# A 2-layer decoder trunk on eight cores: two banks of weight columns side by side in the two halves of TensorE's array, and the token-major layout kept through residual, norms, gates and branches

## The chip, the cores and the metric

One Trainium2 chip, 8 cores, one launch. Each core runs the same program on its own 64 tokens (seven cores share the prompt of 256 tokens with some overlap, the last one has the 64 sample tokens), and each streams all weights of the model from HBM. The time is in device microseconds (us) of the slowest core, the median of several runs.

## The reference

```python
for i in range(DEPTH):                                   # DEPTH = 2, D_MODEL = 1024, D_FF = 2816
    f = swiglu(rmsnorm(h, g_f1_pre), w_f1_gate, w_f1_up, w_f1_down)
    h = h + 0.5 * rmsnorm(f, g_f1_post)
    mo, ... = mixer(rmsnorm(h, g_mix_pre), ...)          # z = u @ w_in; three branches, each with a gate
    h = h + rmsnorm(mo, g_mix_post)                      # mo = sum_b(sigmoid(gate_b) * branch_b @ w_b_out) @ w_o
    f = swiglu(rmsnorm(h, g_f2_pre), w_f2_gate, w_f2_up, w_f2_down)
    h = h + 0.5 * rmsnorm(f, g_f2_post)
    gate = sigmoid(rmsnorm(h, g_ple_pre) @ w_ple_gate)
    h = h + rmsnorm((p[i] @ w_ple_proj) * gate, g_ple_post)
return rmsnorm(h, g_final), ...                          # and the last rows of each branch's input
```

All is in f32. The three branches are a causal pooling, a gated convolution of 3 taps and a convolution of 31 taps with a layer norm.

## The kernel before

**The stream.** The weights are cut into blocks of 128 x 512 f32 (128 input features, a *bank* of 512 output columns). Four blocks are a *chunk* of 1024 KB; `plan()` lists all 210 chunks in the order of use. SP issues one DMA a chunk (L328), into `raw` (10 buffers) and, after the wide stage below, also into `more` (6 buffers). It keeps 4 in flight: chunk c is issued when chunk c - 4 has landed (L321) and the buffer's earlier chunk has been used (L325, L327).

**The phases.** `PHASES` orders a layer: f1_up, f1_dn, glu, short, bg, pool, gate1, gate0, out1, gate2, out0, out2, wo, f2_up, f2_dn, proj, pg. The last chunks of the program are f2_dn's, one of proj (`p @ w_ple_proj`) and four of pg (the gate of the last sublayer).

**A bank.** The activations are the stationary operand, 128 features x 64 tokens, a bank's columns stream past. With 64 tokens only half of the array's columns are used, so blocks with even k accumulate in output partitions 0 to 63 and those with odd k in 64 to 127:

```python
half = MAIN * (b.k % 2)                                                        # L375
mm = pe.matmul(acc(b.q, slice(half, half + MAIN)), s, chunk(c, cols), ...)     # L376
```

ACT copies the bank to SBUF and scales the rows by the pre-norm's factor (`evict`, L512). PE turns it to features on partitions and adds the two halves in the same four matmuls, with a 128 x 64 matrix `fold` of two identities (`turn`, L397). Everything behind works with features on partitions: gates (L540, L546), SwiGLU (L668, L671), branch products and sums (L683, L703), the residual `h` (8 tiles of 128 features x 94 tokens), norms.

**A post stage** (after f1_dn, wo, f2_dn, pg) is a chain: both banks evicted and turned, ACT squares them (L587), PE sums the squares over features with a vector of ones (8 matmuls, `stat`, L407), DVE makes the variance (L720), POOL its power -1/2 (`power`, L883), PE spreads it over all partitions (L420), DVE scales (L767), adds to `h` (L770) and makes the next input `xb` (L729); ACT squares `h` (L574) and PE sums that too. `keep_warm` (L415) puts matmuls without use between the steps: 4, 4 and 10. After pg, a product comes first (L687), and `last_norm` repeats the norm and writes the output (L786, L791; SP's L330).

```python
dve.tensor_tensor(fq[:, s, 0:t], fm(q), gain, ALU.mult)                        # L755
scaled.append(step(dve.tensor_tensor(fq..., over_tiles(spread(t), DT // 2)...  # L767
dve.tensor_tensor(h[:, s, tokens(t)], h..., fq[:, s, 0:t], ALU.add)            # L770
```

**The wide stage.** Layer 0 starts with 94 tokens (30 of history) up to pool, and with weights split in two parts of reduced precision: ACT rounds a chunk (`w_hi`, L494), DVE takes the rest (`w_lo`, L649), PE does three matmuls a block (L382 to L384). It covers the first 45 chunks, but for bg's two; PE, ACT and DVE are busy there.

The trace lists each f32 matmul twice, so the four blocks of a chunk are x8.

## Time and profile before

| what | value |
|---|---|
| runs | 697.96, 698.08, 700.46 us; median 698.08 |
| the profiled execution | 699.62 us; span of its slowest core 698.0 |
| spans of the eight cores | 695.2 to 698.0 us |
| PE, DVE, ACT, POOL busy | 88%, 30%, 28%, 11% of the span |
| read from HBM | 223.14 MB a core, 322 GB/s over the span |
| fold matmuls (L397) | 656 listed, 92.1 us |

Busy shares are of the whole span; the DMA share is the mean over a core's 16 DMA engines. PE's busy time counts matmuls that overlap once. The granted clock of TensorE is given as a share of 2.4 GHz.

### The profile page before, as it was taken

The numbers are of one execution on the slowest core, as the hardware profiler recorded it, in microseconds if no ns is written. First come the engines' busy times: TensorE is split into PE (matmuls) and PEld (weight loads), VectorE is DVE, ScalarE is ACT, GpSimd is POOL, SyncE is SP. The second block draws the span as 40 slices with busy tenths as digits, with TensorE's granted clock in tenths as the row PEclk, the third lists the DMA queues.
The fourth block names the chain that finished last, engine by engine and source line by source line (L and its number), as shares of the span: only waits on it lengthen the run. The fifth ranks groups of instructions, "written<-read, shape, count | busy, mean of one in ns | idle before, by whom it ended". The sixth has DMA issues, their size and how long they took to land.

```text
span 698.0 us, 9741 instructions; the slowest of 8 cores (695.2 to 698.0 us)
## 1 busy us (share of the span) xinstructions
PE 616.8 (88%) x3207; PEld 336.0 (48%) x3207; DVE 208.8 (30%) x380; ACT 198.3 (28%) x288; POOL 75.1 (11%) x104
## 2 busy tenths in 40 slices
PE   2999979899999999967999976799789999777697
PEld 1656656766455644423564432354343564333165
DVE  3788967665621101100121100012601111000012
ACT  3777856364322121101221210113221112110021
POOL 0100000205830000000000000006830000000000
PEclk9999998788999999999999999998989999999999
DMA  8999999999999999999999999999999999999940
GB/s 256 340 339 344 334 322 348 344 336 339 332 328 336 341 347 344 333 336 340 344 333 340 341 333 342 344 337 337 341 333 328 336 340 339 342 332 337 345 147 16
DMA packets 32624, 225.58 MB, mean 323 GB/s; under 512 B 4544, under 2 KB 4672, under 8 KB 5696
## 3 DMA queue, kind: packets, MB, share of 16 engines
q1 hardware_dynamic: 32288, 223.41, 94.9%
q10 hardware_dynamic: 288, 1.54, 0.5%
q8 instruction: 28, 0.46, 0.2%
q14 instruction: 20, 0.16, 0.1%
HBM read 223.14 MB, written 1.80 MB: 322 GB/s over the span
## 4 chain that ended last, share of the span: by engine, by line
DMA 83%; PE 14%; issue 1%; ACT 0%; DVE 0%; SPq 0%; POOL 0%; DVEq 0%; ACTq 0%; POOLq 0%
DMA raw<-in_stream 47%; DMA more<-in_stream 36%; PE ps L382 3%; PE ps L376 2%; PE ps L384 2%; PE ps L383 2%; PE ps L407 1%; PE ps L415 1%; PE ps L397 1%; DVE w_lo L649 0%; PE ps L399 0%; ACT w_hi L494 0%; PE ps L420 0%; POOL rms L883 0%; SPq L321 0%
## 5 line engine op out<-in xcount | busy, mean ns | idle before, releaser
L376 PE MATMUL ps<-raw,xb 128*64 128x512 f32 x576 | 143.2, 638 | 5.2 <-DMA raw<-in_stream 5.1
L512 ACT ACTIVATE z<-ps,rms 128x512 f32<-128x512 f32 (+1 forms) x72 | 49.2, 684 | 229.4 <-PE ps L376 207.8
L649 DVE TENSOR_TENSOR w_lo<-raw,w_hi 128x2048 fp32r<-128x2048 f32 (+2 forms) x72 | 102.3, 1433 | 34.9 <-ACT w_hi L494 34.5
L397 PEld LDWEIGHTS ps<-fold,z 128*128 128x128 f32 x656 | 81.9, 197 | 59.5 <-issue 59.2
L494 ACT ACTIVATE w_hi<-raw 128x2048 fp32r<-128x2048 f32 (+1 forms) x44 | 82.4, 1876 | 50.4 <-DMA raw<-in_stream 38.2
L397 PE MATMUL ps<-fold,z 128*128 128x64 f32 x656 | 92.1, 286 | 0.4
L376 PE MATMUL ps<-more,xb 128*64 128x512 f32 x320 | 76.1, 607 | 10.7 <-DMA more<-in_stream 10.6
L376 PEld LDWEIGHTS ps<-raw,xb 128*64 128x64 f32 x576 | 40.5, 144 | 76.2 <-issue 73.9
L883 POOL TENSOR_TENSOR rms<-var,minus_half 64x1 f32<-64x1 f32 (+2 forms) x20 | 14.7, 738 | 563.4 <-DVE var L720 563.4
L382 PE MATMUL ps<-w_hi,xa 128*94 128x512 f32 x128 | 54.8, 428 | 14.5 <-DVE w_lo L649 14.4
L668 DVE TENSOR_TENSOR gs<-ps,sig 128x128 f32<-128x128 f32 (+1 forms) x44 | 13.5, 307 | 168.5 <-ACT sig L524 167.7
L376 PE MATMUL ps<-raw,mid_main 128*64 128x512 f32 x160 | 40.7, 624 | 21.3 <-DMA raw<-in_stream 21.2
L383 PE MATMUL ps<-w_hi,xa 128*94 128x512 f32 x128 | 53.5, 418 | 0.0
L512 ACT ACTIVATE z<-ps 128x512 f32<-128x512 f32 (+1 forms) x28 | 16.3, 593 | 130.9 <-PE ps L376 107.3
L384 PE MATMUL ps<-w_lo,xa 128*94 128x512 f32 x128 | 53.4, 417 | 0.0
L376 PEld LDWEIGHTS ps<-more,xb 128*64 128x64 f32 x320 | 21.7, 137 | 48.7 <-issue 47.7
L910 POOL TENSOR_TENSOR prod<-cseg,pars 128x496 f32<-128x496 f32 x32 | 37.1, 1188 | 10.5 <-DVE cc L799 10.0
L415 PE MATMUL ps<-ident 128*128 128x128 f32 x280 | 37.7, 284 | 0.0
L755 DVE TENSOR_TENSOR fq<-ps,pars 128x256 f32<-128x256 f32 (+1 forms) x12 | 5.2, 444 | 106.6 <-ACT sq L587 106.6
L376 PE MATMUL ps<-more,mid_main 128*64 128x512 f32 x104 | 25.4, 601 | 13.2 <-DMA more<-in_stream 13.2
L376 PEld LDWEIGHTS ps<-raw,mid_main 128*64 128x64 f32 x160 | 12.9, 140 | 46.1 <-issue 45.6
L382 PEld LDWEIGHTS ps<-w_hi,xa 128*94 128x94 f32 x128 | 22.1, 173 | 26.0 <-issue 17.6
(107 smaller groups left out, 481.6 us busy)
## 6 DMA issues: line engine op xcount, KB each, us to landing
raw<-in_stream SPq DMA_DIRECT2D x150, 1024.0 KB, 12.3
more<-in_stream SPq DMA_DIRECT2D x60, 1024.0 KB, 12.2
hist<-in_hist SPq DMA_DIRECT2D x2, 752.0 KB, 14.2
out_states<-hist ACTq DMA_DIRECT2D x2, 752.0 KB, 11.1
pw<-in_pool_w SPq DMA_DIRECT2D x2, 256.0 KB, 14.3
h<-in_x SPq DMA_DIRECT2D x1, 376.0 KB, 3.1
pars<-in_par SPq DMA_DIRECT2D x1, 348.5 KB, 5.3
out_y<-fq SPq DMA_DIRECT2D x1, 256.0 KB, 3.0
```

What stands on the lines that cost most here:

```text
L376: mm = pe.matmul(acc(b.q, slice(half, half + MAIN)), s, chunk(c, cols), start=b.k < 2, stop=b.k >= j.kt - 2, skip_group_check=True)
L382: pe.matmul(out, s[:, 0:WIDE], hi, start=b.start, stop=False, skip_group_check=True)
L383: pe.matmul(out, s[:, WIDE:2 * WIDE], hi, start=False, stop=False, skip_group_check=True)
L384: mm = pe.matmul(out, s[:, 0:WIDE], lo, start=False, stop=b.stop, skip_group_check=True)
L397: mm = pe.matmul(fm(q)[:, k, :], z[:, q % 2, features], fold[:, :], start=True, stop=True)
L415: pe.matmul(acc(q, slice(0, P), slice(0, P)), ident[:, :], ident[:, :], start=True, stop=True, skip_group_check=True)
L494: act.activation(w_hi[:, s % HOLD, cols], chunk(c, cols), ACT.Copy).then_inc(hi_ready, 2 // parts)
L512: act.activation(z[rows, q % 2, :], acc(q, rows), ACT.Copy, scale=scale).then_inc(z_ready, 1)
L649: dve.tensor_tensor(w_lo[:, s % HOLD, cols], chunk(SPLIT[s], cols), w_hi[:, s % HOLD, cols].bitcast(F32), ALU.subtract).then_inc(lo_ready, ...
L668: a = step(dve.tensor_tensor(g, fm(q)[:, 0:2, :], sig[:, n % 2, :, 0:t], ALU.mult))
L883: pool.tensor_tensor(rms[0:rows, r:r + 1], var[0:rows, r:r + 1], minus_half[0:rows, :], ALU.pow).then_inc(rms_ready, 1)
L910: pool.tensor_tensor(prod[:, n % 2, :].rearrange("p (s r k) -> p s r k", r=SLEN, k=CK), src, w, ALU.mult).then_inc(prod_ready, 1)
```

## The change

The columns of *two* banks now share the array: a job is a pair of banks, tile 0 goes to output partitions 0 to 63, tile 1 to 64 to 127, for the same k, and nothing has to be folded. Half of the features then lie on the lower partitions and half on the upper, with tokens on partitions, and most of the work stays in this layout of 128 x 512:

- the residual `ht`, sums of squares (ACT squares and accumulates along the row into `ss`; PE adds the two halves with one matmul, `row_stat`), post norms, gates (one ACT operation from PSUM), and the branch products and sums;
- only the input `xb` of the next product and the branch sum `xm` are turned, with four 128 x 128 transposes each (`to_features`), in two parts;
- SwiGLU, glu, short, pool and bg are still evicted and turned, two banks at once;
- the post gains, which now vary along the row, come as 16 rows of 512 values in one more DMA (`rows`) and are spread over the partitions by PE (`spread_gain`), in spare time, into three buffers;
- `h` is turned once to tokens in layer 0, behind the first chunks of the mixer (`h_to_tokens` on PE, `take_h` on ACT);
- proj stands ahead of f2_dn instead of behind it, bg and pool of layer 1 form one pair, and there are three buffers (`NFM`) for turned banks instead of four. The wide stage keeps its form. The number of chunks is the same, and the output is written with one row of 512 values a partition.

The core of the diff:

```diff
 BANK = 512
-PHASES = [("f1_up", 2 * DFF // BANK, DT), ("f1_dn", D // BANK, FT),
-          ("glu", 2, DT), ("short", 2, DT), ("bg", 1, DT), ("pool", 1, DT),
-          ("gate1", 2, DT), ("gate0", 2, DT), ("out1", 2, WT), ("gate2", 2, DT), ("out0", 2, WT), ("out2", 2, WT),
-          ("wo", 2, DT), ("f2_up", 2 * DFF // BANK, DT), ("f2_dn", D // BANK, FT), ("proj", 2, PT), ("pg", 2, DT)]
+UPS = -(-DFF // BANK)
...
+WIDE_FIRST = [("f1_up", 2 * DFF // BANK, DT), ("f1_dn", D // BANK, FT), ("glu", 2, DT), ("short", 2, DT), ("bg", 1, DT),
+              ("pool", 1, DT)]
+PAIR_FIRST = [("f1_up", UPS, DT), ("f1_dn", 1, FT), ("glu", 1, DT), ("short", 1, DT), ("plbg", 1, DT)]
+REST = [("gate1", 1, DT), ("gate0", 1, DT), ("out1", 1, WT), ("gate2", 1, DT), ("out0", 1, WT), ("out2", 1, WT),
+        ("wo", 1, DT), ("f2_up", UPS, DT), ("proj", 1, PT), ("f2_dn", 1, FT), ("pg", 1, DT)]
...
+BY_PARTS = (0, 4, 1, 5, 2, 6, 3, 7)
...
+                order = [(i, k, tile) for i in range(count) for k in ks for tile in ((0, 1) if kinds[i] == "pair" else (None,))]
...
-        NACC, NFM, STATB = 3, 4, 7
+        NACC, NFM, TURNB, STATB = 3, 3, 6, 7
...
+            sp.dma_start(rows[0:2 * GAINS, :], rows_dram).then_inc(rows_in, 16)
...
-            sp.wait_ge(y_ready_out, 2)
-            sp.dma_start(y, fq[:, :, 0:MAIN]).then_inc(stored, 16)
+            sp.wait_ge(y_ready_out, 1)
+            sp.dma_start(y, fg[:, :]).then_inc(stored, 16)
...
+                    if j.kind == "pair":
+                        out = acc(b.q, slice(MAIN * b.tile, MAIN * (b.tile + 1)))
+                        mm = pe.matmul(out, s, chunk(c, cols), start=b.start, stop=b.stop, skip_group_check=True)
                         continue
...
+                    if j.kind == "fold":
+                        mm = pe.matmul(fm(q)[:, k, :], z[:, n % 2, features], fold[:, 0:MAIN], start=True, stop=True)
+                    elif j.kind == "wide":
+                        mm = pe.transpose(fm(q)[:, k, :], z[0:t, n % 2, features], ident[0:t, 0:t])
                     else:
-                        mm = pe.transpose(fm(q)[:, k, :], z[0:t, q % 2, features], ident[0:t, 0:t])
+                        mm = pe.transpose(fm(q)[:, k, :], z[:, n % 2, features], ident[:, :])
                 mm.then_inc(turned, 1)
...
+            def row_stat(r, ready, count):
+
+                pe.wait_ge(ready, count)
+                pe.matmul(ps[:, STATB, 2 * r:2 * r + 2], fold[:, :],
+                          ss[:, r:r + 1].broadcast_to([P, 2]), start=True, stop=True, skip_group_check=True).then_inc(stat_full, 1)
...
+            def to_features(use, src, ready, first):
+
+                if USE[use]:
+                    pe.wait_ge(*bank_taken(USE[use] - 1))
+                for part in range(2):
+                    pe.wait_ge(ready, first + part + 1)
+                    for k in range(2 * part, 2 * part + 2):
+                        mm = pe.transpose(ps[:, TURNB, k * P:(k + 1) * P], src[:, k * P:(k + 1) * P], ident[:, :])
+                mm.then_inc(bank_full, 1)
...
+            def h_to_tokens():
+                pe.wait_ge(h_ready, 2)
+                if USE["h0",]:
+                    pe.wait_ge(*bank_taken(USE["h0",] - 1))
+                for k in range(4):
+                    for half in range(2):
+                        out = ps[MAIN * half:MAIN * (half + 1), TURNB, k * P:(k + 1) * P]
+                        mm = pe.matmul(out, h[:, 4 * half + k, HALO:WIDE], ident[:, :], start=True, stop=True, skip_group_check=True)
+                mm.then_inc(bank_full, 1)
...
             def post(L, n):
-                r, t = RMS[L, f"post{n}"], post_width(L, n)
-                q = Q[L, POSTS[n], 1] + 1
+                q = min(len(JOBS), Q[L, POSTS[n], 0] + 1)
                 keep_warm(q, WARM["squares"])
-                stat(r, 0, t, squared, squares(L, n) - 2)
+                row_stat(RMS[L, f"post{n}"], ss_post, NARROW[L, n] + 1)
                 keep_warm(q, WARM["rms"])
-                spread_out(r, t)
-                if n != 2:
-                    keep_warm(q, WARM["x"])
+                if (L, n) != (DEPTH - 1, 3):
+                    to_features(("x", *NEXT[L, n]), ht, ht_ready, 2 * NARROW[L, n])
...
+            def gate(q):
+
+                j, n = JOBS[q], GATED[q]
...
+                at = 0 if j.ph == "pg" else BRANCHES.index(int(j.ph[4]))
...
+                act.activation(gt[:, at % 2, :], acc(q, slice(0, P)), ACT.Sigmoid, scale=scale).then_inc(gate_ready, 1)
...
+            def sum_squares(src, r, signal):
+                act.activation(unread, src, ACT.Square, accum_out=ss[:, r:r + 1]).then_inc(signal, 1)
...
             def post(L, n, c):
-                t = post_width(L, n)
-                act.wait_ge(stat_full, RMS[L, f"post{n}"])
-                for i, s in enumerate(HALVES):
-                    if n < 3:
-                        q = Q[L, POSTS[n], i]
-                        act.wait_ge(turned, q + 1)
-                        src = fm(q)
-                    else:
-                        act.wait_ge(fq_ready, 2 * L + i + 1)
-                        src = fq[:, s, 0:t]
-                    act.activation(sq[:, s, 0:t], src, ACT.Square).then_inc(squared, 1)
+                q = Q[L, POSTS[n], 0]
+                if n == 3:
+                    gate(q)
+                    act.wait_ge(ple_ready, L + 1)
+                    sum_squares(part[:, :], RMS[L, f"post{n}"], ss_post)
+                else:
+                    act.wait_ge(chunk_done, c + 1)
+                    sum_squares(acc(q, slice(0, P)), RMS[L, f"post{n}"], ss_post)
                 hi_ahead(c)
-                square_h(L, n)
+                act.wait_ge(ht_ready, 2 * NARROW[L, n] + 2)
+                nxt_l, nxt_n = NEXT[L, n]
+                sum_squares(ht[:, :], RMS[nxt_l, f"pre{nxt_n}"], ss_pre)
+
+            def take_h():
...
+                    act.wait_ge(bank_full, USE["h0",] + 1)
+                    act.activation(ht[:, 2 * part * P:2 * (part + 1) * P], ps[:, TURNB, 2 * part * P:2 * (part + 1) * P],
...
+            def branch(q):
...
+                at = BRANCHES.index(int(j.ph[3]))
+                dve.wait_ge(*acc_used(Q[j.L, f"gate{BRANCHES[at]}", 0]))
+                dve.wait_ge(chunk_done, j.end + 1)
+                out, g = acc(q, slice(0, P)), gt[:, at % 2, :]
+                if at == 0:
...
+            def post(L, n, c):
+                r, e = RMS[L, f"post{n}"], NARROW[L, n]
+                q = Q[L, POSTS[n], 0]
+                if n == 3:
+                    dve.wait_ge(*acc_used(q))
+                    dve.tensor_tensor(part[:, :], acc(Q[L, "proj", 0], slice(0, P)), gt[:, 0, :], ALU.mult).then_inc(ple_ready, 1)
+                    dve.wait_ge(ple_ready, L + 1)
+                    dve.wait_ge(gain_ready, e + 1)
+                    made = step(dve.tensor_tensor(fg[:, :], part[:, :], gain[:, e % GBUF, :], ALU.mult))
+                else:
+                    dve.wait_ge(ss_post, e + 1)
+                    dve.wait_ge(gain_ready, e + 1)
+                    dve.tensor_tensor(fg[:, :], acc(q, slice(0, P)), gain[:, e % GBUF, :], ALU.mult).then_inc(post_taken, 1)
+                variance(r, P, D, 4.0 if n in (0, 2) else 1.0)
+                if n < 3:
+                    dve.wait_ge(*acc_used(q))
+                else:
+                    after(made)
...
+                dve.wait_ge(rms_ready, r + 1)
+                for k in range(2):
+                    s = slice(k * BANK // 2, (k + 1) * BANK // 2)
+                    dve.scalar_tensor_tensor(ht[:, s], fg[:, s], rms[:, r:r + 1], ht[:, s], ALU.mult, ALU.add).then_inc(ht_ready, 1)
...
+                nxt_l, nxt_n = NEXT[L, n]
+                for k in range(2):
+                    gains = over_tokens(PRE[nxt_n], nxt_l, 0, DT, MAIN).rearrange("p (h s) t -> p s h t", h=2)[:, 2 * k:2 * k + 2, :, :]
+                    dve.wait_ge(bank_full, USE["x", nxt_l, nxt_n] + 1)
+                    dve.tensor_tensor(two_halves(xb[:, :, :], 2 * k, 2 * k + 2), turn_bank(2 * k, 2 * k + 2), gains, ALU.mult).then_inc(xn_ready, 1)
...
             def last_norm():
                 r = RMS[DEPTH, "pre0"]
...
+                dve.wait_ge(ht_ready, 2 * len(NARROW))
+                dve.wait_ge(gain_ready, GAINS)
+                g = step(dve.tensor_tensor(part[:, :], ht[:, :], gain[:, (GAINS - 1) % GBUF, :], ALU.mult))
+                variance(r, P, D)
+                after(g)
+                dve.wait_ge(rms_ready, r + 1)
+                dve.tensor_scalar(fg[:, :], part[:, :], rms[:, r:r + 1], None, ALU.mult).then_inc(y_ready_out, 1)
```

**Order on PE, from the end of f2_dn in layer 1 to the end of the program.** `mid_main` is f2_dn's input, `p_raw` proj's, `xb` pg's; `ps<-ident` are keep-warm matmuls. Before:

```order
L376 MATMUL ps<-more,mid_main 64x512 x24
L397 MATMUL ps<-fold,z 128x64 x8
L415 MATMUL ps<-ident 128x128 x4
L407 MATMUL ps<-ones,sq 64x2 x8
L415 MATMUL ps<-ident 128x128 x4
L420 MATMUL ps<-ident,rms 128x64
L376 MATMUL ps<-raw,p_raw 64x512 x4
L407 MATMUL ps<-ones,sq 128x2 x8
L376 MATMUL ps<-raw,xb 64x512 x8
L397 MATMUL ps<-fold,z 128x64 x8
L376 MATMUL ps<-raw,xb 64x512 x8
L397 MATMUL ps<-fold,z 128x64 x8
```

Now, to the program's end:

```order
L514 MATMUL ps<-raw,mid_main 64x512 x4
L561 MATMUL ps<-ident 128x128 x4
L554 MATMUL ps<-ss,fold 128x2
L561 MATMUL ps<-ident 128x128 x4
L570 MATMUL ps<-ident,ht 128x128 x4
L514 MATMUL ps<-raw,xb 64x512 x4
L554 MATMUL ps<-ss,fold 128x2
L514 MATMUL ps<-raw,xb 64x512 x12
L561 MATMUL ps<-ident 128x128 x4
L554 MATMUL ps<-ss,fold 128x2
L561 MATMUL ps<-ident 128x128 x4
L554 MATMUL ps<-ss,fold 128x2
```

The folds, the sums of 8 and proj's blocks are gone from this place, four transposes have come, and pg's 16 blocks stand together but for one sum.

**Order on DVE, behind pg.** `gt` is the gate, `m` and proj's bank its partner. Before:

```order
L687 TENSOR_TENSOR fq<-m,gt 128x4x64 x2
L757 TENSOR_TENSOR fq<-fq,pars 128x4x64 x2
L720 TENSOR_SCALAR var<-ps 64x1
L767 TENSOR_TENSOR fq<-fq,ps 128x4x64 x2
L770 TENSOR_TENSOR h<-h,fq 128x4x64 x2
L786 TENSOR_TENSOR fq<-h,pars 128x4x64 x2
L720 TENSOR_SCALAR var<-ps 64x1
L791 TENSOR_TENSOR fq<-fq,ps 128x4x64 x2
```

Now:

```order
L974 TENSOR_TENSOR part<-ps,gt 128x512
L977 TENSOR_TENSOR fg<-part,gain 128x512
L930 TENSOR_SCALAR var<-ps 128x1
L992 SCALAR_TENSOR_TENSOR ht<-fg,rms,ht 128x256 x2
L1008 TENSOR_TENSOR part<-ht,gain 128x512
L930 TENSOR_SCALAR var<-ps 128x1
L1012 TENSOR_SCALAR fg<-part,rms 128x512
```

Scaling and addition have become one operation, which reads the factor from SBUF, so nothing is spread by PE in between.

**Order on ACT in the wide stage, where the residual is turned.** `w_hi` is the rounding of a chunk. Now (before, the row of `ht` is missing and the rest is the same):

```order
L762 ACTIVATE sq<-h 128x4x94
L763 ACTIVATE sq<-h 128x4x64
L680 ACTIVATE w_hi<-raw 128x2048
L785 ACTIVATE ht<-ps 128x256 x2
L680 ACTIVATE w_hi<-raw 128x2048
L700 ACTIVATE z<-ps,rms 94x512
```

Two evictions stand between the roundings of two chunks.

## Rows read from the trace of the kernel before

**Rows 1.** Page: span, DMA share in 40 slices, chain that ended last by engine.
```profile
span 698.0 us, 9741 instructions; the slowest of 8 cores (695.2 to 698.0 us)
...
DMA  8999999999999999999999999999999999999940
...
DMA 83%; PE 14%; issue 1%; ACT 0%; DVE 0%; SPq 0%; POOL 0%; DVEq 0%; ACTq 0%; POOLq 0%
```
**Rows 2.** Stretches: engines' busy us (instructions), granted clock, DMA share, GB/s.
```profile
640.00:660.00 20.00, 12.38 (x52) 3.53 (x48) 0.00 (x0) 0.39 (x1) 0.00 (x0) 1.00 1.01 342
...
696.00:697.40 1.40, 0.00 (x0) 0.00 (x0) 0.00 (x0) 0.00 (x0) 0.00 (x0) 0.99 0.80 187
```
**Rows 3.** Timeline of SP: start, us, DMA issue; last chunk and output.
```profile
663.40 0.33 SPq L328 DMA_DIRECT2D raw<-in_stream  x1
...
694.72 0.62 SPq L330 DMA_DIRECT2D out_y<-fq  x1
```
**Rows 4.** DMA issues from 655 to 680 us: count, size, median us to landing.
```profile
raw<-in_stream SPq DMA_DIRECT2D x3, 1024.0 KB, 11.8
```
**Rows 5.** Timeline, end of f2_dn to pg: start, us, instruction, [idle before].
```profile
660.86 1.94 PE L376 MATMUL ps<-more,mid_main 128*64 128x512 f32 x8 [1.40 <-DMA more<-in_stream]
...
662.95 0.60 ACT L512 ACTIVATE z<-ps 128x512 f32<-128x512 f32 x1 [2.74 <-PE ps L376]
...
667.04 0.15 DVE L720 TENSOR_SCALAR var<-ps 64x1 f32<-64x1 f32 x1 [1.07 <-PE ps L407]
667.33 0.54 POOL L883 TENSOR_TENSOR rms<-var,minus_half 64x1 f32<-64x1 f32 x1 [97.05 <-DVE var L720]
...
668.36 1.94 PE L376 MATMUL ps<-raw,p_raw 128*64 128x512 f32 x8
...
672.24 5.35 PE L376 MATMUL ps<-raw,xb 128*64 128x512 f32 x16
```
**Rows 6.** Timeline, second bank of pg to the output.
```profile
679.45 3.65 PE L376 MATMUL ps<-raw,xb 128*64 128x512 f32 x16
...
683.32 0.69 ACT L512 ACTIVATE z<-ps,rms 128x512 f32<-128x512 f32 x1 [3.32 <-PE ps L376]
...
684.24 0.38 ACT L546 ACTIVATE gt<-ps 128x256 f32<-128x256 f32 x1 [0.23 <-PE ps L397]
684.72 0.43 DVE L687 TENSOR_TENSOR fq<-m,gt 128x256 f32<-128x256 f32 x1 [12.14 <-ACT gt L546]
...
685.17 1.11 PE L415 MATMUL ps<-ident 128*128 128x128 f32 x8
...
693.88 0.75 DVE L791 TENSOR_TENSOR fq<-fq,ps 128x256 f32<-128x256 f32 x2 [1.24 <-PE ps L420]
```
**Rows 7.** Groups by shape, ACT and DVE: count, busy us, mean ns, idle before.
```profile
L512 ACT ACTIVATE z<-ps 128x512 f32<-128x512 f32 x26 | 15.3, 595 | 130.9 <-PE ps L376 107.3 <-PE ps L397 23.6
...
L620 ACT ACTIVATE hist<-sseg 128x64 f32<-128x64 f32 x2 | 0.5, 255 | 0.0
...
L649 DVE TENSOR_TENSOR w_lo<-raw,w_hi 128x512 fp32r<-128x512 f32 x30 | 20.7, 699 | 11.0 <-ACT w_hi L494 10.7 <-issue 0.2
...
L755 DVE TENSOR_TENSOR fq<-ps,pars 128x256 f32<-128x256 f32 x10 | 4.2, 425 | 106.6 <-ACT sq L587 106.6
...
L744 DVE COPY xb<-fq 128x512 f32<-128x512 f32 x1 | 0.4, 416 | 0.0
```
**Rows 8.** Stretches of pg's two banks, matmuls of L376 alone: PE, PEld, clock, DMA, GB/s.
```profile
672.20:677.60 5.40, 5.35 (x16) 1.46 (x16) 0.68 0.04 15
679.40:683.10 3.70, 3.65 (x16) 1.06 (x16) 1.00 0.00 0
```
**Rows 9.** Waits of SP's queue from 160 to 176 us: total, times, longest.
```profile
SPq L327 <- PE ps L376: 5.8, 2, 4.2
```
**Rows 10.** Stretches around that wait, all engines (columns as in rows 2).
```profile
165.00:168.00 3.00, 3.00 (x15) 0.93 (x12) 3.00 (x2) 0.94 (x1) 0.00 (x0) 0.81 0.99 311
168.00:172.00 4.00, 4.00 (x19) 2.89 (x18) 2.97 (x6) 1.58 (x4) 2.81 (x4) 0.81 0.98 332
```

More of the change, by code:

```diff
@@ L77, in plan @@
+            first, last = {}, {}
+            for i, k, tile in order:
+                first.setdefault(i, k)
+                last[i] = k
+            for i, k, tile in order:
                 beg.setdefault(i, len(chunks))
                 end[i] = len(chunks)
-                if len(row) == BLOCKS:
-                    chunks.append(row)
-                    row = []
-            last = max(end.values())
-            for i in range(banks):
-                steps = [end[i] + 1, end[i] + 2, end[i] + 3]
-                if ph in DUE:
-                    steps = [min(n, last + DUE[ph]) for n in steps]
-                wide = L == 0 and ph in WIDE_PHASES
-                jobs.append(Job(L, ph, i, kt, wide, beg[i], end[i], *steps))
+                add(Block(len(jobs) + i, k, tile, k == first[i], k == last[i]))
@@ L133 @@
 SLOTS = slots()
-FINE = (0, JOBS[Q[DEPTH - 1, "f2_dn", 1]].end)
+FINE = (0,)
 EVENTS = [(0, "pre0")]
@@ L505, in evict @@
[L505 to L512 removed]
+                scale = rms_of(j) if j.ph in SCALED else 1.0
```

650 lines of the change are left out of this document (380 added, 270 removed).

## The prediction

> **What bounds the kernel now.** I read the page first, then the stages by time, then the two ends of the stream. The span is 698.0 us, the DMA engines are at 9 tenths or more in all slices but the first and the last two, and the chain that ended last is 83% DMA [rows 1]. Between 640 and 660 us the DMA share is 1.01 at 342 GB/s while PE is busy 12.38 us of 20 [rows 2]. So up to the end of the stream only bytes count: a chunk of 1024 KB takes 1,048,576 B / 342 GB/s = 3.07 us, PE needs 1.94 us for it [rows 5], and whatever the change saves on PE, ACT or DVE there is worth nothing.
>
> What is not covered is the tail. SP issues the last chunk at 663.40 [rows 3]; such an issue takes 11.8 us to land [rows 4], so the stream ends at 675.2. The span ends at 698.0: 22.8 us later, a chain of small steps. That is where the change can pay. Two anchors in it: PE ends the last chunk of f2_dn at 660.86 + 1.94 = 662.80 and starts pg at 672.24, 9.44 us later [rows 5]; it ends pg at 679.45 + 3.65 = 683.10, and 14.9 us follow to the end of the span [rows 6].
>
> **The change, part by part.** *Stream.* The number of chunks stays 210 and their size the same; the gain rows add 16 x 2 KB = 32 KB ahead of chunk 0, at 342 GB/s 0.1 us. SP issues it in between two issues while pars is still moving. I charge 0.1 us (0 to 0.5).
>
> *Turned banks.* The fold matmuls of most banks, the two-part evictions, the doubled squares and their 8-step sums leave PE, ACT and DVE. All but the last few lie beside DMA that runs at full share [rows 2]: nothing. If that cover went, PE would have 3.07 - 1.94 = 1.1 us of slack a chunk still.
>
> *Layer 0, wide stage.* Here PE is late already: SP waited once 4.2 us for it [rows 9], yet the DMA share was 0.99 and 0.98 just then [rows 10], since earlier chunks were still in flight. The change adds 8 matmuls that turn h and, on ACT, two evictions of 128x256 between the roundings of two chunks. 8 keep-warm matmuls of 128x128 would be 2 x 1.11 us by the row of four [rows 6], and the two halves may overlap, so 1.1 to 2.2 us later on PE. Whether it shows depends on the cover that is left, which no row gives; I take 0 (the row with the wait shows no gap), upper end 3 us, kept as a rival.
>
> *Order of proj.* proj moves ahead of f2_dn. Its 1.94 us on PE [rows 5] and its turning leave the tail, but f2_dn now ends one chunk later: its last chunk is the one whose landing releases SP's issue at 663.40 [rows 3] (four are in flight). PE ends f2_dn at 663.40 + 1.94 = 665.3 instead of 662.8: a loss of 2.5 us that belongs to the sum.
>
> *From f2_dn to pg.* Now one chain: ACT squares the bank in PSUM and sums along the row; DVE scales it by the gain; the sum over halves is one matmul, hidden beside DVE; variance; power; DVE adds to ht in two halves; PE turns; DVE scales to xb. Durations: ACT 128x512 from PSUM 0.595 as a plain copy [rows 7]; accumulating is not shown, at least that, at most one small ACT operation more (0.255 [rows 7]); I take 0.70. DVE 128x512: 0.699 [rows 7]. Variance 0.15, power 0.54 [rows 5]. Two DVE operations of 128x256 in a row 0.75, keep-warm matmuls 1.11/8 = 0.14 a listed pass [rows 6], so two transposes 0.3 (0.2 to 0.6), and one DVE operation of 128x256 0.425 [rows 7]. A hand-over between engines is 0.10 to 0.22 (662.80 to ACT 662.95; variance end 667.19 to POOL 667.33 [rows 5]; PE 683.10 to ACT 683.32, ACT 684.62 to DVE 684.72 [rows 6]); I take 0.15 and count seven. Sum: 0.70 + 0.70 + 0.15 + 0.54 + 0.75 + 0.30 + 0.43 + 7 x 0.15 = 4.6 us against 9.44. pg starts at 665.3 + 4.6 = 669.9.
>
> *pg.* No fold between its banks any more, and no proj to turn. Two chunks take 3.65 us at a granted clock of 1.00 [rows 8], so four take 7.3, and the row sum inside 0.28. That ends at 677.5; the last chunk lands at 675.2 and needs 1.94, 677.1, so PE holds it, barely. But the first pg bank of before took 5.35 us: its granted clock was 0.68 on the mean, partly the lower level of 1.2 GHz, right after the post stage with its waits [rows 8]. The post stage of after has fewer matmuls to bridge it (no sums of 8, no fold, no proj). So I charge the slowest core the same 5.35 - 3.65 = 1.7 us: pg ends at 679.2 instead of 683.1.
>
> *From pg to the end.* ACT's gate, from PSUM, 0.22 + 0.69 [rows 6]; DVE product 0.15 + 0.70; then four keep-warm matmuls stand on PE ahead of the row sum and wait for that product: 0.15 + 1.11, more than ACT's square beside it; row sum 0.28; variance 0.30 with hand-over; power 0.69; two additions 0.90; square of ht 0.85; sum 0.43; variance 0.30; power 0.69; last scaling 0.15 + 0.42 (a 128x512 copy 0.416 [rows 7]; 0.3 to 0.7). That is 8.0 us. Then output: before, from the end of the last DVE step (693.88 + 0.75 [rows 6]) to the end 3.4 us. In it 256 KB moved in 1.4 us at 187 GB/s [rows 2], in pieces of 64 values; now a partition's row is one piece. At the stream's 342 GB/s it is 0.77 us, a gain of 0.6 (0 to 0.6): 2.8. Sum 10.8 us against 14.9.
>
> *Sum.* 679.2 + 10.8 + 0.1 = 690.1 against a span of 698.0: 7.9 us less. The profiled execution took 699.62 us, 1.54 above the median 698.08; I take the 7.9 us off the median: **690.2 us**.
>
> *A rule against it.* In the DMA-bound stretch PE works 12.38 us of 20, waits for each chunk, and its granted clock stays 1.00 [rows 2], though f2_dn has no fold matmuls inside it. The Trainium skill (TensorE: Matmul & The Clock Gate, section HAM oscillation — how this bites in real kernels) says that an array that waits for DMA after every batch of matmuls falls back to half rate each time and pays for it in every batch. By that rule taking the folds out is harmful, and the whole stream would run at the lower level, as in (d) below; by the row it costs nothing until the tail. I go by the row.
>
> **The rivals.** (a) *Full clock in pg on every core*: without the 1.7 us, **688.5**. For it: the second bank of before had 1.00 [rows 8], and pg now starts 2.3 us sooner; against: the slowest core had the drop, and the slowest of eight counts.
>
> (b) *pg wholly at the lower clock*: each chunk doubles from 1.83 to 3.65, so 7.3 us in place of 1.7: **695.8**, within 0.5% of before. Against: 5.35 us is not 7.3 for the first bank, and the second recovered [rows 8].
>
> (c) *The wide stage stalls DMA*: the 4.2 us wait [rows 9] grows by 2 to 4, and what the chunks in flight don't cover is lost: 2 to 4 us, **692 to 694**. Against: share 0.98 to 0.99 there [rows 10].
>
> (d) *Slower: PE becomes the bound of the stream because its clock stays low.* Place: all chunks behind the wide stage, some 155. Price: a chunk at half clock takes 3.65 + 0.1 = 3.75 us against 3.07, 0.68 lost each. The ring's 16 buffers less the 4 in flight cover 12 x 3.07 = 37 us, that is 54 chunks; 12 more eat the gain of 7.9, so from 66 such chunks on it is slower, and with all 155 it costs (155 - 54) x 0.68 = 69 us: **about 760**. For it: the folds stood between the chunks of most phases and are gone. Against: 1.00 between 640 and 660 [rows 2]. The same price would follow if the two halves' matmuls did not overlap, but before they alternated halves too (by the parity of k).
>
> (e) *The tail is no shorter than it looks*: the row sums on ACT cost 0.25 more each on a path with three of them, and the 19 hand-overs up to the 0.22 that a row shows, or twice what I took: 1.5 to 4 us, **692 to 694**, still faster.
>
> **How the numbers follow.** The forecast has 0.48, (a) 0.26, (b) 0.06, (c) 0.08, (d) 0.04, (e) 0.08. A measurement of this kernel can tell some 0.5% from no change: faster means below 694.6. Forecast, (a), (c) and (e) lie there, less their upper edges: 0.87; same 0.08, (b) and those edges; slower 0.05, (d) and what else could stall the stream. The unknown prices together reach from 0.5 us below to 2.3 above. From (a) less 2 us, which also takes in a span that varies, to the upper end of (c) and (e): 686.5 to 694.0.
>
> **What would show it.** Right: chunks still 3.1 us apart, no longer a wait of SP than before outside the wide stage; f2_dn ends near 665 and pg starts 4 to 5.5 us later; pg without a gap and ending near 678 to 679, some cores with a granted clock at the lower level in it; 10 to 11 us from there to the end, with two powers in between and a shorter output. Wrong: SP waiting for PE over 4.2 us with DMA share below 0.9 in the wide stage; PE without waits for DMA behind it; or a chain behind pg of over 13 us.

## The result and the profile after

The changed kernel takes 691.46 us (median of 8 runs, 690.78 to 692.61), the kernel before on the same chip 699.95 us: a ratio of 0.9875, 95% interval 0.9842 to 0.9908. The forecast was 690.2 us in a range of 686.5 to 694.0; that is 7.9 us less than before, and 8.5 us less were measured. The profiled execution took 691.11 us; spans of its cores are 684.6 to 689.6 us, and the slowest is core 3 (before, core 0).

The page after, first its span, then PE's busy time, the DMA share in 40 slices, the packets, the chain that ended last, and the issue of the output:

```profile
span 689.6 us, 7596 instructions; the slowest of 8 cores (684.6 to 689.6 us)
...
PE 535.3 (78%) x2429; PEld 250.3 (36%) x2429; DVE 198.4 (29%) x314; ACT 158.5 (23%) x213; POOL 73.3 (11%) x105
...
DMA  8999999999999999999999999999999999999990
...
DMA packets 31750, 225.47 MB, mean 327 GB/s; under 512 B 3536, under 2 KB 3664, under 8 KB 4832
...
DMA 65%; PE 28%; DVE 2%; issue 1%; ACT 1%; SPq 0%; POOL 0%; POOLq 0%; DVEq 0%; ACTq 0%
...
out_y<-fg SPq DMA_DIRECT2D x1, 256.0 KB, 2.0
```

PE's busy share fell from 88% to 78%, and the DMA line has the same nines as [rows 1]; the slice of 4 tenths near its end has become one of 9, since less of the span is left behind the last landing. SP's waits between 150 and 176 us (total, times, longest) are those of [rows 9], 0.3 us longer:

```profile
SPq L451 <- PE ps L503: 6.1, 2, 4.5
```

So the stream did not change and the tail did. Timeline from the end of f2_dn to pg, to be held against [rows 5]:

```profile
664.64 1.94 PE L514 MATMUL ps<-raw,mid_main 128*64 128x512 f32 x8 [1.78 <-DMA raw<-in_stream]
666.51 1.16 PE L561 MATMUL ps<-ident 128*128 128x128 f32 x8
666.68 0.60 ACT L766 ACTIVATE xm<-ps 128x512 f32<-128x512 f32 x1 [30.07 <-PE ps L514]
667.17 0.20 ACT L766 ACTIVATION_READ_ACCUMULATOR xm<-ps 128x1 f32 x1
...
667.54 0.69 DVE L981 TENSOR_TENSOR fg<-ps,gain 128x512 f32<-128x512 f32 x1 [30.15 <-ACT xm L766]
667.72 1.14 PE L561 MATMUL ps<-ident 128*128 128x128 f32 x8
...
668.44 0.55 POOL L1105 TENSOR_TENSOR rms<-var,minus_half 128x1 f32<-128x1 f32 x1 [99.87 <-DVE var L930]
669.09 0.88 DVE L992 SCALAR_TENSOR_TENSOR ht<-fg,rms,ht 128x256 f32<-128x256 f32 x2 [0.80 <-POOL rms L1105]
669.72 0.81 PE L570 MATMUL ps<-ident,ht 128*128 128x128 f32 x4 [0.86 <-DVE ht L992]
...
670.63 0.76 DVE L1000 TENSOR_TENSOR xb<-ps,pars 128x256 f32<-128x256 f32 x2 [0.67 <-PE ps L570]
671.20 1.94 PE L514 MATMUL ps<-raw,xb 128*64 128x512 f32 x8 [0.68 <-DVE xb L1000]
...
673.38 5.37 PE L514 MATMUL ps<-raw,xb 128*64 128x512 f32 x24
```

f2_dn ends at 664.64 + 1.94 = 666.58, pg starts at 671.20 and ends at 678.75. Its two stretches show the clock at the upper level of 2.4 GHz (the columns are as in [rows 8]); the first bank of before stood at 0.68 there:

```profile
671.20:673.20 2.00, 1.94 (x8) 0.55 (x8) 1.00 0.15 61
673.30:678.80 5.50, 5.37 (x24) 1.63 (x24) 1.00 0.02 10
```

Behind pg the chain is the one of the prediction. Timeline, to be held against [rows 6]:

```profile
679.25 0.69 ACT L714 ACTIVATE gt<-ps,rms 128x512 f32<-128x512 f32 x1 [8.46 <-PE ps L514]
680.04 0.69 DVE L974 TENSOR_TENSOR part<-ps,gt 128x512 f32<-128x512 f32 x1 [6.32 <-ACT gt L714]
...
680.88 1.13 PE L561 MATMUL ps<-ident 128*128 128x128 f32 x8 [2.13 <-DVE part L974]
...
681.85 0.28 PE L554 MATMUL ps<-ss,fold 128*128 128x2 f32 x2
...
683.19 0.88 DVE L992 SCALAR_TENSOR_TENSOR ht<-fg,rms,ht 128x256 f32<-128x256 f32 x2 [0.80 <-POOL rms L1105]
...
686.66 0.49 DVE L1012 TENSOR_SCALAR fg<-part,rms 128x512 f32<-128x512 f32 x1 [0.80 <-POOL rms L1105]
687.22 0.35 SPq L454 DMA_DIRECT2D out_y<-fg  x1
```

**Where the 8.4 us of span came from** (slowest core after less slowest core before): f2_dn ends 3.8 us later (666.58, 662.79), the way to pg is 4.8 us shorter (4.62, 9.44), pg with what stands in it 3.3 us (7.55, 10.86), the way from there to the end 4.1 us (10.81, 14.9).

### The profile page after: what moved, and what is told of

Its sections match the earlier page's. It is cut to its first block, busy times and chain, and to the rows that moved or that the text cites. A ratio compares the mean times of both kernels' runs of the same rounds, so it can differ in the third digit from the quotient of the medians.

```text
span 689.6 us, 7596 instructions; the slowest of 8 cores (684.6 to 689.6 us)
## 1 busy us (share of the span) xinstructions
PE 535.3 (78%) x2429; PEld 250.3 (36%) x2429; DVE 198.4 (29%) x314; ACT 158.5 (23%) x213; POOL 73.3 (11%) x105
## 4 chain that ended last, share of the span: by engine, by line
DMA 65%; PE 28%; DVE 2%; issue 1%; ACT 1%; SPq 0%; POOL 0%; POOLq 0%; DVEq 0%; ACTq 0%
DMA raw<-in_stream 51%; DMA more<-in_stream 14%; PE ps L514 9%; PE ps L519 5%; PE ps L521 5%; PE ps L520 5%; DVE w_lo L867 1%; PE ps L536 1%; ACT w_hi L680 1%; PE ps L547 1%; PE ps L503 1%; PE ps L591 1%; POOL rms L1105 0%; PE ps L570 0%; PE ps L561 0%
## 5 line engine op out<-in xcount | busy, mean ns | idle before, releaser
L514 PE MATMUL ps<-raw,xb 128*64 128x512 f32 x528 | 130.3, 620 | 40.5 <-DMA raw<-in_stream 36.5
L514 PE MATMUL ps<-more,xb 128*64 128x512 f32 x304 | 72.4, 600 | 24.5 <-DMA more<-in_stream 20.4
L1105 POOL TENSOR_TENSOR rms<-var,minus_half 128x1 f32<-128x1 f32 (+2 forms) x20 | 12.8, 642 | 556.2 <-DVE var L930 556.2
L519 PE MATMUL ps<-w_hi,xa 128*94 128x512 f32 x128 | 56.5, 441 | 14.3 <-DVE w_lo L867 14.3
L886 DVE TENSOR_TENSOR gs<-ps,sig 128x256 f32<-128x256 f32 (+2 forms) x29 | 11.1, 384 | 186.1 <-ACT sig L728 185.3
L520 PE MATMUL ps<-w_hi,xa 128*94 128x512 f32 x128 | 55.1, 431 | 0.0
L700 ACT ACTIVATE z<-ps,rms 128x512 f32<-128x512 f32 (+2 forms) x38 | 25.2, 664 | 108.0 <-PE ps L514 81.5
L981 DVE TENSOR_TENSOR fg<-ps,gain 128x512 f32<-128x512 f32 x5 | 3.5, 692 | 113.8 <-ACT xm L766 113.8
L728 ACT ACTIVATE sig<-ps 128x256 f32<-128x256 f32 (+2 forms) x35 | 12.0, 343 | 88.6 <-PE ps L538 88.2
L521 PEld LDWEIGHTS ps<-w_lo,xa 128*94 128x94 f32 x128 | 23.2, 181 | 10.3 <-issue 0.3
L1020 DVE TENSOR_REDUCE cc<-prod 128x16 f32<-128x496 f32 x32 | 21.0, 667 | 19.6 <-POOL prod L1132 19.6
## 6 DMA issues: line engine op xcount, KB each, us to landing
pw<-in_pool_w SPq DMA_DIRECT2D x2, 256.0 KB, 14.9
```

The lines of the kernel that those rows point to most:

```text
L514: mm = pe.matmul(out, s, chunk(c, cols), start=b.start, stop=b.stop, skip_group_check=True)
L519: pe.matmul(out, s[:, 0:WIDE], hi, start=b.start, stop=False, skip_group_check=True)
L520: pe.matmul(out, s[:, WIDE:2 * WIDE], hi, start=False, stop=False, skip_group_check=True)
L521: mm = pe.matmul(out, s[:, 0:WIDE], lo, start=False, stop=b.stop, skip_group_check=True)
L700: act.activation(z[rows, n % 2, cols], acc(q, rows, cols), ACT.Copy, scale=scale).then_inc(z_ready, 1)
L728: act.activation(parts(sig, q), src, f).then_inc(sig_ready, 1)
```

## The experiments

Times differ between chips (the kernel before took 699.95 to 703.7 us in the comparisons below), so each version is given by its ratio to the kernel before in the same comparison. Five points are open: whether the work taken from the stream was worth something after all, how much delay the wide stage covers, what kept the clock up in pg, what the reorder of proj did, and the shape of the output.

### Fold work put back into the stream

```diff
+ if b.start and b.tile == 1 and not (j.L == DEPTH - 1 and j.ph in ("proj", "f2_dn", "pg")):
+     for _ in range(3):
+         for t in range(2):
+             o = (n - 1 + t) * BANK
+             pe.matmul(acc(b.q, slice(MAIN * t, MAIN * (t + 1))), s, chunk(c, slice(o, o + BANK)), start=True, stop=False, ...)
```

> The changed kernel with three more pairs of 64x512 matmuls, results overwritten, in each of the paired jobs but the last proj, f2_dn and pg: about 2.9 us a job, some 100 us of PE busy time in all, as much as the fold matmuls that the change took away (92 us listed), spread over the stream. Theory: the stream is bound by DMA and PE had 1.1 us of slack a chunk, so that the work saved there was worth nothing: time within 0.5 us of the changed kernel's. Rival: PE's relief in the stream is what shortened it, and the time goes back to within 2 us of the kernel before.

Ratio 0.9837 (0.9810 to 0.9865), span 689.4 us. PE's row on its page:

```profile
PE 637.1 (92%) x2861; PEld 294.9 (43%) x2861; DVE 199.3 (29%) x314; ACT 158.4 (23%) x213; POOL 75.4 (11%) x105
```

101.8 us more PE work than the changed kernel, and no time (the change itself has 0.9842 on the same chip, in the last comparison below): the rival falls. So the 81.5 us of PE busy time that the change saved (616.8 against 535.3 us) were worth nothing where they lay beside DMA at full share.

### A delay in the wide stage

```diff
+ if c == H0_AT + 1 and b.start:
+     for _ in range(40):
+         pe.matmul(out, s[:, 0:WIDE], hi, start=True, stop=False, skip_group_check=True)
```

> The changed kernel with 40 more first matmuls of a wide block in chunk 46 of the order, layer 0's mixer, where PE is late and SP has waited for it: some 10 us more PE work in one place, results overwritten. Theory of the prediction (rival c): the DMA in flight covers part of a wait of SP there, and what is over that shows one for one. SP's longest wait grows from 4.5 us to some 14 us, the three chunks still in flight cover at most 9 us in all, so the DMA share falls below 0.9 in that place and the span becomes 4 to 8 us longer than the changed kernel's. Rival: the stream has slack there or catches up later, since buffers come free sooner in the paired phases: the wait grows, the last chunk lands as before, and the time stays within 1 us of the changed kernel's.

Ratio 0.9963 (0.9931 to 0.9994): about 0.9 to 1.2% above the changed kernel's two ratios, 6 to 9 us. On core 3 the added matmuls take 9.54 us, and the windows behind them (columns as in [rows 2]) show what DMA lost:

```profile
155.00:160.00 5.00, 5.00 (x26) 3.49 (x25) 0.88 (x1) 2.00 (x2) 0.00 (x0) 1.00 0.89 310
160.00:165.00 5.00, 5.00 (x24) 3.47 (x23) 4.13 (x4) 4.53 (x4) 0.00 (x0) 1.00 0.50 129
165.00:170.00 5.00, 5.00 (x26) 3.52 (x25) 2.56 (x2) 3.20 (x5) 0.74 (x1) 1.00 0.95 280
170.00:175.00 5.00, 5.00 (x27) 2.30 (x25) 3.23 (x3) 3.61 (x4) 4.09 (x3) 1.00 0.73 246
175.00:180.00 5.00, 5.00 (x26) 3.26 (x23) 4.47 (x5) 1.34 (x4) 1.22 (x2) 1.00 0.89 256
```

The missing shares add up to (0.11 + 0.50 + 0.05 + 0.27 + 0.11) x 5 = 5.2 us; in the first profile of the change the shares in these windows are 0.94 to 1.01. The theory holds: what is over the cover shows in the time. One detail was wrong: SP's longest wait is not the one for PE (6.0 us), it is 7.8 us for DVE's `w_lo`, which was late behind PE. By core 3 the cover in the wide stage is some 3 to 4 us (9.5 us added; 5.2 us of DMA lost, and the last chunk landed at 682.0 instead of 675.5 us). That is an estimate: the two profiles come from different chips, and in the second profile of the change, which is from the same chip as this run, the last chunk of f2_dn reaches PE anywhere from 659.9 to 664.0 us on the six cores that had no stall. With 0.3 us more of waiting the change stayed inside this cover in its first profile. In its second it did not, as the comparison of the three orders shows.

### Without the keep-warm matmuls

```diff
-                keep_warm(q, WARM["squares"])
                 row_stat(RMS[L, f"post{n}"], ss_post, NARROW[L, n] + 1)
-                keep_warm(q, WARM["rms"])
```

> The changed kernel without the keep-warm matmuls in the post stages of the paired part (4 ahead of the row sum, 4 behind it, at each post). Clock theory: they are what keeps TensorE's granted clock at 1.00 through the 4.6 us chain between f2_dn and pg, so that the 1.7 us that the prediction charged did not occur. Without them the granted clock at the start of pg falls below 1.00 on the slowest core, and pg takes 1.7 to 7 us more than 7.55 us. Rival: the clock in pg does not hang on those matmuls but on the stream of f2_dn's ahead of it; pg stays at 7.5 us at 1.00, and the time is the same or shorter by what the four matmuls ahead of the last row sums cost on the path, 0.2 to 0.4 us a post in the tail.

Ratio 0.9866 (0.9846 to 0.9887), which cannot be told from the changed kernel's. The profile can: pg takes 9.06 to 10.76 us on the eight cores instead of 7.55 (8.82 on core 1 of the change, which waits for its last chunk), and its first quarter 3.45 to 3.68 us on every core instead of 1.94. Windows of pg on core 0:

```profile
667.00:670.70 3.70, 3.65 (x8) 0.79 (x8) 0.50 0.42 159
671.10:676.60 5.50, 5.47 (x24) 1.70 (x24) 0.98 0.01 3
```

The clock theory holds: without these matmuls PE idles 0.93, 1.86 and 0.68 us between the steps of the chain (core 0), and the clock is at the lower level of 1.2 GHz at the start of pg on all eight cores. The 8 keep-warm matmuls of the post stage prevent it on all cores or most (a second profile of the changed kernel, below, has two cores where they don't). The tail from pg to the end is the same (10.7 to 10.9 us), so the rival's saving there did not show.

Idle time is not the whole of it. In the kernel before, PE has no gap of over 0.1 us between f2_dn and pg; ahead of pg stand the sums with a vector of ones, on core 0

```profile
670.39 1.92 PE L407 MATMUL ps<-ones,sq 128*128 128x2 f32 x16
```

and pg's first bank is at 0.68 there all the same [rows 8], and as slow on three more of the eight cores. What brought the clock down on these four is not shown.

### The kernel before with proj ahead of f2_dn

```diff
-  ("f2_dn", D // BANK, FT), ("proj", 2, PT), ("pg", 2, DT)]
+  ("proj", 2, PT), ("f2_dn", D // BANK, FT), ("pg", 2, DT)]
```

> The kernel before, with one thing of the change alone: proj ahead of f2_dn. Theory: f2_dn's last chunk lands one step of 3.1 us later, so f2_dn ends near 666 instead of 662.8; the chain from there to pg loses proj's 1.94 us and is 7.3 to 7.6 us instead of 9.44; the turning of proj leaves the place between pg's banks. Sum: 0 to 1.5 us faster than before, which the measurement can hardly tell from no change (ratio 0.998 to 1.000): the gain of 8 us is not the reorder's but that of the shorter chains. Rival: the reorder is most of the gain: 4 us or more faster than before, 695 or less.

Ratio 1.0053 (1.0031 to 1.0075): *slower*, which neither theory had. The chain is as expected (on core 0 from 665.80 to 673.26, 7.46 us). What was left out is the clock. PE on core 0:

```profile
673.26 3.23 PE L376 MATMUL ps<-raw,xb 128*64 128x512 f32 x8 [2.08 <-DVE xb L729]
676.41 2.29 PE L407 MATMUL ps<-ones,sq 128*128 128x2 f32 x16
678.64 5.37 PE L376 MATMUL ps<-raw,xb 128*64 128x512 f32 x24
```

PE idles 2.08 us where proj stood, and pg starts at the lower level on all eight cores (its first quarter takes 2.96 to 3.68 us instead of 1.94; in the kernel before four cores had a slow first bank). It takes 10.6 to 10.8 us on three of them and 13.4 to 15.8 us on the others, where the lower level lasted longer or a clock of 0.81 came behind it.

### The same with the gap filled

```diff
-                if n != 2:
-                    keep_warm(q, WARM["x"])
+                keep_warm(q, WARM["x"] if n != 2 else 6)
```

> The kernel before with proj ahead of f2_dn, and 6 keep-warm matmuls where proj's blocks stood, behind the spreading of the factor in f2_dn's post stage (1.7 us of PE work in a gap of 2.1 us). With proj ahead alone the granted clock was 0.50 at the start of pg on all eight cores, against four of eight in the kernel before, and pg took 10.7 to 15.8 us instead of 9.2 to 10.9. Clock theory: the idle PE of 2.1 us ahead of pg is what brought the clock down; with the gap filled it is 1.00 at the start of pg on most cores, pg takes 8.9 to 9.3 us there, and the time is 2 to 5 us below the one with proj ahead alone, 0.5 to 1.5 us below before (ratio 0.998 to 1.000). Rival: the clock falls for another cause (the stretches with low PE work in f2_dn ahead): then 0.50 on all cores as without, and a ratio of 1.005.

Ratio 1.0011 (0.9987 to 1.0036). Core 3, PE ahead of pg and in it:

```profile
671.20 1.60 PE L415 MATMUL ps<-ident 128*128 128x128 f32 x12
673.36 1.94 PE L376 MATMUL ps<-raw,xb 128*64 128x512 f32 x8 [0.55 <-DVE xb L728]
675.22 1.95 PE L407 MATMUL ps<-ones,sq 128*128 128x2 f32 x16
677.10 5.37 PE L376 MATMUL ps<-raw,xb 128*64 128x512 f32 x24
```

By the two ratios, which come from different comparisons and whose intervals just overlap, six useless matmuls give back most of what the reorder cost. The profile is clearer: on no core did pg start at 0.50, which the rival had on all. But only on cores 2 and 3 did it take 9.1 us, as was expected of most; on the other six 11.0 to 12.3, at 0.81 and, on five of them, with a stretch of 0.50 that came later, inside pg. What brought that one is not shown. Both runs say the same of the reorder: without the shorter chain it is worth nothing or less.

### The change with proj behind f2_dn again

```diff
-        ... ("proj", 1, PT), ("f2_dn", 1, FT), ("pg", 1, DT)]
+        ... ("f2_dn", 1, FT), ("proj", 1, PT), ("pg", 1, DT)]
```

> The changed kernel, but with proj's chunk behind f2_dn again, as it was before the change. Theory: moving proj ahead was no gain by itself, it only trades 3.1 us of landing time for work that would lie beside the wait for pg's last chunk. f2_dn's last chunk then lands one step of 3.1 us sooner, f2_dn ends about 3 us sooner on PE, the chain of 4.6 us from there to pg starts 3 us sooner, proj's 1.94 us lie inside it, and pg is no longer held by the chain but by the landing of the last chunk (675.5 us on the slowest core) plus its own 1.94: pg ends near 677.4 instead of 678.75. Expected 0.5 to 1.5 us faster than the changed kernel, 690 against 691.5, a ratio to the kernel before of about 0.986. Rival: the reorder is a good part of the gain, since proj's chunk stands on PE in the chain (1.94 us and its wait for the chunk): then pg starts later than 671 us in spite of f2_dn's earlier end and the time is 1 to 3 us above the changed kernel's.

Ratio 0.9816 (0.9791 to 0.9840). Slowest core, PE from the end of f2_dn:

```profile
661.40 1.94 PE L514 MATMUL ps<-more,mid_main 128*64 128x512 f32 x8 [1.48 <-DMA more<-in_stream]
...
667.21 1.94 PE L514 MATMUL ps<-raw,p_raw 128*64 128x512 f32 x8
...
673.73 1.94 PE L514 MATMUL ps<-raw,xb 128*64 128x512 f32 x8 [0.64 <-DMA raw<-in_stream]
...
676.10 1.94 PE L514 MATMUL ps<-raw,xb 128*64 128x512 f32 x8 [0.43 <-DMA raw<-in_stream]
```

f2_dn ends 3.2 us sooner than in the change, proj fits in behind the chain, and pg waits for its chunks again: on all eight cores it ends 2.0 to 2.1 us behind the last landing, in the change up to 3.25 us behind it. The tail is 10.7 us. The ratio is lower than expected (0.986); how much of that is the order, the last comparison below tells better.

### proj last

```diff
+        ... ("f2_dn", 1, FT), ("pg", 1, DT), ("proj", 1, PT)]
...
                     dve.wait_ge(*acc_used(q))
+                    dve.wait_ge(chunk_done, c + 1)
                     dve.tensor_tensor(part[:, :], acc(Q[L, "proj", 0], slice(0, P)), gt[:, 0, :], ALU.mult)...
```

> The changed kernel with proj's chunk behind pg as the last of the program, the product waiting for proj and not for the gate. Theory, from the kernel with proj behind f2_dn, where pg waits for landings and the tail is 10.7 us from the end of the last matmul of pg: the chunk that lands last no longer has a gate behind it, for ACT takes the gate (0.5 us to its start, 0.69 of its own, 0.1 to DVE) while proj's chunk lands. From the end of proj's matmuls to the end of the span 9.4 to 9.7 us in place of 10.7; the last landing and 2.05 us of PE behind it as they are. 1.0 to 1.4 us faster than with proj behind f2_dn, 1.5 to 3 us faster than the changed kernel. Rival: pg now starts straight behind the chain with nothing of proj ahead of it, its clock falls, and it ends later than the last landing: then no gain.

Ratio 0.9797 (0.9772 to 0.9822). ACT's gate now runs while the last chunk lands (core 3):

```profile
675.47 0.69 ACT L714 ACTIVATE gt<-ps,rms 128x512 f32<-128x512 f32 x1 [8.48 <-PE ps L514]
675.66 1.94 PE L514 MATMUL ps<-raw,p_raw 128*64 128x512 f32 x8 [0.70 <-DMA raw<-in_stream]
...
677.70 0.69 DVE L975 TENSOR_TENSOR part<-ps,gt 128x512 f32<-128x512 f32 x1 [7.77 <-PE ps L514]
```

From the end of proj's matmuls to the end of the span it takes 9.3 to 9.5 us on the eight cores, at the lower end of what was expected. Core 3 is not the slowest, though: on cores 6 and 7 (spans 689.0 and 689.7 us) the clock stood at 0.81, pg ended later than the last landing, and PE came to proj 1.0 to 1.5 us behind it. There the rival's condition held.

### The three orders in one comparison

> The changed kernel unaltered, on the same chip and against the same runs of the kernel before as the next two, since times differ by up to 5 us from chip to chip. Theory: ratio to the kernel before 0.985 to 0.990 as first measured, above that of the other two. Rival: the other two orders only looked faster because of the chip, and all three ratios agree within 0.002.

> proj's chunk behind f2_dn, as in the run of that order above. Theory: 0.5 to 2 us below the changed kernel in the same call, by the 0.7 us that pg's end comes nearer to the last landing and the 0.25 us in the tail. Rival: no difference over 0.5 us.

> proj's chunk last. Theory: the tail behind the last landing is 2.3 + 9.3 = 11.6 us, against 2.05 + 10.7 = 12.75 with proj behind f2_dn, and 3.25 + 10.8 = 14.0 on the slowest core of the changed kernel: 1 to 1.3 us below proj behind f2_dn, 2 to 3 us below the changed kernel. Rival: the cores' last landings differ by more than that from run to run and hide it: below the changed kernel by under 1 us.

| order | median (range) | ratio, interval |
|---|---|---|
| the change | 693.29 us (689.63 to 696.18) | 0.9842, 0.9809 to 0.9876 |
| proj behind f2_dn | 690.35 us (689.94 to 692.38) | 0.9822, 0.9790 to 0.9855 |
| proj last | 690.53 us (688.49 to 693.52) | 0.9817, 0.9784 to 0.9850 |

Both orders are 2.8 to 2.9 us below the change by the medians, though the intervals overlap, and they cannot be told from each other. The rival of the first text, all three ratios within 0.002, is missed by a hair (0.0025), so that the order is worth something is likely and not shown. The 1.1 us that the shorter tail should give proj last did not show in the time: on the slowest core of its profile the clock stood at 0.81, pg took 9.15 us, and PE came to proj at 677.25, 1.2 us behind the last landing. There the order has less slack than proj behind f2_dn.

The changed kernel's own second profile holds the piece that was missing in its first. On its slowest core, pg's two stretches:

```profile
674.80:678.50 3.70, 3.62 (x8) 0.83 (x8) 0.54 0.22 89
678.60:684.10 5.50, 5.37 (x24) 1.63 (x24) 1.00 0.00 0
```

The same profile shows something that the first did not: rival (c). On cores 0 and 1, its two slowest, the wide stage stalled DMA. Core 1, stretches with all engines (columns as in [rows 2]) and SP's waits between 150 and 176 us:

```profile
165.00:170.00 5.00, 5.00 (x23) 2.70 (x23) 2.21 (x3) 2.97 (x4) 3.98 (x3) 0.81 0.71 251
170.00:175.00 5.00, 5.00 (x23) 2.54 (x20) 4.48 (x5) 1.87 (x5) 1.21 (x2) 0.81 0.79 203
...
SPq L451 <- PE ps L503: 9.3, 2, 7.6
```

SP waited 7.6 us for PE at once, 4.5 us in the first profile, and the two missing shares are (0.29 + 0.21) x 5 = 2.5 us. f2_dn ends at 670.2 us on core 1 and 669.3 on core 0, on the other six cores between 661.9 and 665.9. So this execution (696.18 us, the slowest of the change in the table) was late for this reason too, and not by the order of its chunks alone. Cores 0 and 1 of the run with the output in pieces (its profile is of 694.07 us) show the same, with DMA shares of 0.91 and 0.93 from 150 to 190 us; the other six have 0.99 or 1.00. In all, of 72 records of a core in the nine profiles with the change (the delay experiment left out) 4 have a share under 0.95 there, and of 24 in the three with the kernel before or its reorders none has. The clock was 0.81 in that place on all four, but also on cores 2 and 3 of the first profile, which had 0.99 and 1.00. Why these four stalled, and whether the change makes it more frequent, stays open.

### The output in pieces of 64 values

```diff
-            sp.dma_start(y, fg[:, :]).then_inc(stored, 16)
+            sp.dma_start(y, h[:, :, 0:MAIN]).then_inc(stored, 16)
...
```

> The changed kernel, but the output is laid out in pieces of 64 values, as before the change, instead of one row of 512 values a partition; the last scaling writes the same 512 values a partition. Theory: the output's transfer goes back from 2.0 us to about 3.0 us from issue to landing and the span ends 0.6 to 1.0 us later, everything ahead of the issue stays within 0.2 us. Rival: the transfer's time is its fixed latency and the shape does not matter: landing 2.0 us, end unchanged.

From its page, the output's issue:

```profile
out_y<-h SPq DMA_DIRECT2D x1, 256.0 KB, 2.9
```

2.9 us to landing against 2.0 (the page has 1024 more packets under 512 B, 256 KB in pieces of 256 B), and the way from pg to the end is 11.4 to 12.5 us on the eight cores against 10.6 to 11.4: the theory holds. In the time (ratio 0.9861, 0.9838 to 0.9884) 0.9 us cannot be seen.

## Why the prediction held, and where it missed

| step | forecast | first profile, core 3 | second profile, core 1 |
|---|---|---|---|
| f2_dn ends | 665.3 | 666.58 | 670.16 |
| from there to pg | 4.6 | 4.62 | 4.63 |
| pg | 7.6 + 1.7 | 7.55 | 9.24 |
| from pg to the end | 10.8 | 10.81 | 10.61 |
| span | 690.1 | 689.56 | 694.64 |

**The stream** was read rightly: its savings were worth nothing, and putting as much work back cost nothing.

**The wide stage** did not stall in the first profile, as the prediction took it, and the delay experiment puts the cover that no row of before showed at some 3 to 4 us. In the second profile it stalled on the two slowest cores: SP waited 7.6 us for PE and the DMA share was 0.71, which is the first sign that the prediction had named for being wrong. There f2_dn ends 4.9 us later than forecast, part of it by this stall. So the 0 for this stage was right for the runs behind the 691.46 us as far as they were profiled, and rival (c) is real in some executions.

**The step that missed** in the first profile is "So I charge the slowest core the same 5.35 - 3.65 = 1.7 us". pg took 7.55 us at a granted clock of 1.00; the condition of rival (a) held there. The mechanism is real and its size was right: in the second profile two cores of eight, the slowest one among them, took 3.6 us for the first quarter of pg instead of 1.94, and without the keep-warm matmuls all eight did. Nor was the direction wrong: with fewer matmuls in the post stage the clock does fall, as the run without keep-warm shows. What the prediction misjudged is that the matmuls which stayed are enough for the shorter chain on most cores: PE's longest idle there is 0.86 us, against 1.86 us without them and 2.08 us in the kernel before with proj ahead. Its reason for the drop before, a "post stage with its waits", does not fit either, since PE had no such waits. A chance on the cores that fall would have been the right form of this term, not a fixed 1.7 us.

**Off by 1.3 us the other way** is the end of f2_dn. The prediction took the landing from core 0, and on core 0 it is right (665.42 for 665.3). The slowest core after is another one, whose chunk landed 1.2 us later than that on core 0. That these two errors nearly cancel in the span is luck.

**Chain and tail** are right to 0.1 us in sum. In the tail that too is luck: the steps from pg to the last scaling took 8.4 us instead of 8.0 (687.15 less 678.75), the output behind them 2.4 instead of 2.8. ACT took 0.5 us and not 0.22 to start the gate behind pg's last matmul, and the output gained 0.9 us or more instead of 0.6. The four keep-warm matmuls ahead of the first row sum behind pg (680.88 for 1.13 us) held it, as forecast, until 681.85.

**proj** was charged as a loss of 2.5 us that belongs to the sum, and it was one (2.6 us on core 0). The prediction did not ask whether the loss could be avoided: with proj where it was, pg is bound by its last landing and not by the chain, and the comparison that holds both orders gives 0.2% less time by the ratios, 0.4% by the medians, at the edge of what it can tell.

**The rule that was weighed.** In the stream after, PE works 13.19 us of 20 between 640 and 660 us, waits for each chunk, and the granted clock is 1.00, as in [rows 2]; where one chunk was 5.26 us late, the clock stood at 0.50 from 426.4 to 433.0:

```profile
426.40:433.00 6.60, 4.41 (x12) 1.47 (x14) 0.00 (x0) 0.00 (x0) 0.00 (x0) 0.50 0.97 341
...
640.00:660.00 20.00, 13.19 (x56) 3.78 (x52) 0.00 (x0) 0.00 (x0) 0.00 (x0) 1.00 0.99 341
```

The Trainium skill (TensorE: Matmul & The Clock Gate, section HAM oscillation — how this bites in real kernels) says that the array falls to half rate before every batch in a kernel where the wait for DMA is longer than the compute of the batch ahead of it; the prediction left this condition out. With it the trace agrees: a chunk's matmuls take 1.94 us, the one wait of 5.26 us brought 0.50, and those of 0.8 to 1.4 us between 640 and 660 us did not. So the 760 us of rival (d) did not come. In these 6.6 us at 0.50 the share of DMA was still 0.97: a short fall of the clock costs nothing where DMA is the bound, and 1.7 us where a chain is.

## What to carry to other kernels

In a kernel bound by its stream, look first at the engines behind the last landings: 102 us of PE work put into the stream moved nothing, and a shorter chain of small steps behind it moved 8 us. The exception is a stage where the other engines are as busy as DMA: some 10 us of PE work in the wide stage cost 6 to 9 us. Before matmuls are taken out of such a chain, look at what they do for TensorE's clock: a reorder that removed 1.94 us of work from it made the kernel 0.5% slower, and with six useless matmuls in the gap it could not be told from before. Putting last in the stream the chunk that has the least to follow it cut what comes behind its matmuls to 9.3 to 9.5 us, from 10.7; in the time that was not shown, and on cores with the clock at 0.81 PE came to that chunk late.
